# Output stages joined, one projection stage, and softmax denominators added up on POOL, in a hybrid attention and mLSTM layer on eight cores

### What is the reference?

```
h = rmsnorm(x);  aq,ak,av,iq,ik,iw,az, mq,mk,mv,mi,mf,mo,mz = split(h @ w_in)
# attention branch: an indexer scores every key; the best 256 are attended to
scores = sum_h relu(iq_h . ik) * iw_h * scale ; causal ; top 256
p = softmax(q . k / sqrt(128) over the chosen) ; att = (p @ v) * silu(az)
# mLSTM branch (prompt: chunks; decode: one step on a state C, n, m)
C' = a*C + w*(v k^T); n' = a*n + w*k; h = (C q ...)/max(|den|, exp(-m))
mo_ = rmsnorm(h)*ml_norm_w * sigmoid(mo) * silu(mz)
y = rmsnorm(x + concat(att, mo_) @ w_out) * final_norm_w
```

### What does the change do?

**One projection stage.** The entries of planB are appended to planA; the results (MOZ, MQS, MKS, MVS, GS) live through both attentions. The second stage, with its reload of h, goes.

```diff
-                             ("tok", C_IW, 16, "WI", 0, None), ("tok8", C_AK, 512, "srow", 0, None), ("ik", C_IK, 64, "srow", 512, None)]
+                             ("tok", C_IW, 16, "WI", 0, None), ("tok8", C_AK, 512, "srow", 0, None), ("ik", C_IK, 64, "srow", 512, None),
+                             ("tok8", C_MQ, 512, "MQS", 0, None), ("tok8", C_MK, 512, "MKS", 0, None),
+                             ("tok8", C_MV, 512, "MVS", 0, None), ("tok8", C_MV + 512, 512, "MVS", 512, None), ("tok8", C_MI, 8, "GS", 0, None),
+                             ("tok", C_MO, 512, "MOZ", 0, AF.Sigmoid), ("tok", C_MO + 512, 512, "MOZ", 512, AF.Sigmoid),
+                             ("tok", C_MZ, 512, "ztmp", 0, AF.Silu), ("tok", C_MZ + 512, 512, "ztmp", 512, AF.Silu)]
```

```diff
+                    TI = (0, 2, 4, 6, 7, 5, 3, 1)
+                    NKB = [4 * t + 4 for t in TI]
...
                             def front(i, kvh, kb):
+                                n = TURN[i, kvh, kb]
-                                w.wait_ge(eb_w, F)
+                                w.wait_ge(eb_w, n - 1)
...
-                                e.matmul(PB[6][:, 0:512], lhsT=Vsb[:, kb, kvh * 128:(kvh + 1) * 128], rhs=PT[:, F % 4, :], start=(kb == 0), stop=last)
-                                pv_mm.then_inc(e.matmul(PB[7][:, 0:512], lhsT=ones_bf[:], rhs=PT[:, F % 4, :], start=(kb == 0), stop=last))
+                                pv_mm.then_inc(e.matmul(PB[6][:, 0:512], lhsT=Vsb[:, kb, kvh * 128:(kvh + 1) * 128], rhs=PT[:, F % NPT, :], start=(kb == 0), stop=last))
+                            def weight_sums(g):
...
+                                w.wait_ge(dp_w, FR0[i] + (kvh + 1) * NKB[i])
+                                w.wait_ge(eb_w, n - 1)
+                                qk_mm.then_inc(e.matmul(SBK[n % 2][:, 0:512], lhsT=onesf[:], rhs=dsum[:, g % 2, :], start=True, stop=True))
...
                             def weights(i, kvh, kb):
+                                w.wait_ge(qk_mm, n + 1)
+                                w.wait_ge(pv_mm, F - NPT + 1)
+                                w.wait_ge(dp_w, F - NPT + 1)
+                                eb_w.then_inc(e.activation(PT[:, F % NPT, :], SBK[n % 2][:, 0:512], AF.Exp, scale=SC_ATT))
...
+                            def add_weights(i, kvh, kb):
...
+                                w.wait_ge(eb_w, TURN[i, kvh, kb] + 1)
+                                if kb == 0:
...
+                                    dp_w.then_inc(e.tensor_copy(d, PT[:, F % NPT, :]))
+                                else:
+                                    w.wait_ge(dp_w, F)
+                                    dp_w.then_inc(e.tensor_tensor(d, d, PT[:, F % NPT, :], op=ALU.add))
```

```diff
+                            for g in range(2):
+                                for hh2 in range(2):
+                                    cs = slice(hh2 * 8, hh2 * 8 + 8)
+                                    wo_in[0].then_inc(e.dma_start(out=WoA[:, g, cs, :], in_=w_out_v[:, cs, g * 512:(g + 1) * 512]), 16)
                             new_z.then_inc(e.memset(kg[:, 2, :], 0.0))
```

```diff
+        JOBS = ([(t, g) for t in range(3) for g in (0, 1)] + [(t, g) for t in range(3) for g in (2, 3)] +
+                [(t, g) for t in range(3, NT2) for g in range(4)])
...
+            @block.sync
+                st_in.then_inc(e.dma_start(out=NS[:], in_=st_n), 16)
+                st_in.then_inc(e.dma_start(out=MS[:], in_=st_m), 16)
...
+                mln_in.then_inc(e.dma_start(out=mlnw_bc[:], in_=mlnorm_w.partition_broadcast(128)), 16)
+                for t in range(2):
+                    hm_in[t].then_inc(e.dma_start(out=hml[:, t, :], in_=hml_scr[t]), 16)
+                for t in range(3):
+                    y_in[t].then_inc(e.dma_start(out=ypre[:, t, :], in_=xrows2(t)), 16)
+                st_in.then_inc(e.dma_start(out=CS[:], in_=st_C.rearrange("s h (a p) d -> p (s h a) d", p=128)), 16)
+                f_in.then_inc(e.dma_start(out=fnw_bc[:], in_=fnorm_w.partition_broadcast(128)), 16)
...
+                for t in range(NT2):
...
+                    w.wait_ge(yn_w, t + 1)
...
+                    if 1 <= t and t + 2 < NT2:
+                        w.wait_ge(y_o[(t + 2) % 3], 16 * ((t + 2) // 3))
+                        y_in[(t + 2) % 3].then_inc(e.dma_start(out=ypre[:, (t + 2) % 3, :], in_=xrows2(t + 2)), 16)
...
+            @block.scalar
...
+                turned(0)
+                small_rows()
+                gates()
+                turned(1)
+                rows_out(0, 4)
+                turned(2)
+                rows_out(4, 8)
...
+                for t in range(NT2):
+                    squares(t)
+                    if 4 <= t < NOWN:
+                        state(t - 4)
+                    if 3 <= t + 2 < NOWN:
+                        turned(t + 2)
...
+            @block.vector
...
+                gates()
+                for n, (t, g) in enumerate(JOBS):
+                    add(n)
...
```

More of the change, by code:

```diff
@@ L829, in evacA, with gate_product, after @@
                         return copy(out, tview(pb[:, 0:n]))
+                    def gate_product(e, w, ev_a):
+                        def after(g, table):
+                            if planA[g][3] != "ztmp":
+                                return
+                            off = planA[g][4]
+                            for pg, job, on_act, cnt in table:
+                                if pg == g:
+                                    t = job[1]
+                                    w.wait_ge(ev_a, cnt)
+                                    z_w.then_inc(e.tensor_tensor(MOZ[:, t, off:off + 512], MOZ[:, t, off:off + 512],
+                                                                 ztmp[:, (NT2 * (off // 512) + t) % 2, :], op=ALU.mult))
+                        return after
                     def store_new_rows(e, w, table, ev_a, ev_d):
@@ L881, in merged, with den_due @@
                         return out
+                    GROUPS = [(i, kvh) for i in range(NOWN) for kvh in range(2)]
+                    TURN, n_ = {}, 0
+                    for g_, (i_, kvh_) in enumerate(GROUPS):
+                        for kb_ in range(NKB[i_]):
+                            TURN[i_, kvh_, kb_], n_ = n_, n_ + 1
+                            if kb_ == 2 and g_ > 0:
+                                TURN["den", g_ - 1], n_ = n_, n_ + 1
+                    TURN["den", len(GROUPS) - 1] = n_
+                    SBK = (PB[5], PB[7])
+                    dp_w = sig("dp_w")
+                    def den_due(i, kvh, kb):
+                        return 2 * i + kvh - 1 if kb == 2 and 2 * i + kvh > 0 else None
                     with nc.Block() as block:
@@ L1024, in _ @@
                                     weights(*at_)
[L1025 to L1026 removed]
+                                    if at_[2] == 0 and 2 * at_[0] + at_[1] > 0:
+                                        values_out(2 * at_[0] + at_[1] - 1)
+                                    if den_due(*at_) is not None:
+                                        finish(den_due(*at_))
                                 if i + 2 < NOWN:
                                     drain(CK0[i + 3])
[L1029 removed]
+                            values_out(len(GROUPS) - 1)
+                            finish(len(GROUPS) - 1)
                         @block.gpsimd
@@ L1044, in _ @@
+                            for i, kvh in GROUPS:
+                                for kb in range(NKB[i]):
+                                    add_weights(i, kvh, kb)
+                                    if den_due(i, kvh, kb) is not None:
+                                        finish(den_due(i, kvh, kb))
+                            finish(len(GROUPS) - 1)
                         @block.vector
```

765 lines of the change are left out of this document (383 added, 382 removed).

### What does the profiler show before the change?

One profiled execution on the slowest core, in us unless ns is written; L12 is line 12 of the kernel. 1 busy time (PEld: TensorE's weight loads), 2 busy tenths in 40 slices (PEclk: granted clock), 3 DMA queues, 4 the chain that ended last, 5 costly groups with the idle time before them and its releaser, 6 DMA issues. The chain is left out here.

```text
span 2668.1 us, 29948 instructions; the slowest of 8 cores (2611.6 to 2668.1 us)
## 1 busy us (share of the span) xinstructions
PE 1726.7 (65%) x10429; PEld 797.5 (30%) x10562; DVE 1086.1 (41%) x1889; ACT 869.2 (33%) x1375; POOL 251.1 (9%) x222
## 2 busy tenths in 40 slices
PE   2589989989985599656667776464312138921295
PEld 1244444444443255311112222123312113410142
DVE  1134234334334010068899998602566300025014
ACT  1133233243232001168888994242100001111003
POOL 2000100100101000001000000001023210330000
PEclk9788787787787799858899999896555568955698
DMA  9611111122110644300000000004200295131833
GB/s 167 104 47 62 52 68 56 45 68 68 48 55 37 134 64 64 42 1 1 1 1 1 1 1 1 0 0 82 49 3 8 65 154 88 32 95 40 220 64 142
DMA packets 90572, 148.73 MB, mean 56 GB/s; under 512 B 17065, under 2 KB 75825, under 8 KB 82618
## 3 DMA queue, kind: packets, MB, share of 16 engines
q0 software_dynamic: 64464, 60.54, 15.8%
q1 hardware_dynamic: 25962, 86.27, 9.6%
HBM read 183.96 MB, written 23.35 MB: 78 GB/s over the span
## 5 line engine op out<-in xcount | busy, mean ns | idle before, releaser
L1093 DVE TENSOR_SCALAR_CACHE_REDUCE mbias<-acc,sm 128x512 bf16<-128x512 f32 (+7 forms) x144 | 376.2, 2613 | 17.9 <-DVE sm L1095 0.7
L976 ACT ACTIVATE Rb<-pq 128x1024 bf16<-128x1024 f32 x288 | 287.4, 1043 | 21.1 <-PE pq L919 15.4
L397 PE MATMUL pq<-W_mv,hT 128*128 128x512 bf16 x1023 | 265.2, 419 | 27.0 <-DMA W_mv<-w_in 26.8
L989 ACT ACTIVATE PT<-pq 128x512 bf16<-128x512 f32 x288 | 175.3, 609 | 173.6 <-PE pq L930 170.5
L751 PE MATMUL pq<-hT2a,Wba 128*128 128x512 bf16 (+1 forms) x1152 | 194.0, 332 | 39.3 <-DMA Wba<-w_in 39.3
L929 PE MATMUL pq<-QT,KTI 128*128 128x512 bf16 x254 | 101.5, 399 | 149.6 <-ACT PT L989 92.6
L760 PE MATMUL pq<-Wbb,hT2b 128*128 128x512 bf16 (+1 forms) x642 | 148.3, 392 | 72.9 <-DMA Wbb<-w_in 72.1
L560 DVE CAST Vaug<-pq 128x512 bf16<-128x512 f32 x64 | 44.3, 693 | 328.6 <-PE pq L397 328.6
L397 PEld LDWEIGHTS pq<-W_mv,hT 128*128 128x128 bf16 x1024 | 108.0, 106 | 170.2 <-issue 125.8
L414 PE MATMUL pq<-W_kv,hT 128*128 128x512 bf16 x481 | 127.1, 423 | 20.0 <-DMA W_kv<-w_in 17.6
L751 PEld LDWEIGHTS pq<-hT2a,Wba 128*128 128x128 bf16 x1152 | 98.1, 99 | 135.2 <-issue 48.1
(11 more groups left out here) (370 smaller groups left out, 2336.5 us busy)
## 6 DMA issues: line engine op xcount, KB each, us to landing
xt<-xk SPq DMA_DIRECT2D x32, 1024.0 KB, 5.9
Wbb<-w_in POOLq DMA_DIRECT2D x16, 1024.0 KB, 15.4
Wba<-w_in POOLq DMA_DIRECT2D x14, 1024.0 KB, 14.9
ypre<-xk SPq DMA_DIRECT2D x8, 1024.0 KB, 18.9
Wbo<-w_out POOLq DMA_DIRECT2D x8, 1024.0 KB, 24.0
y_out<-ypre SPq DMA_DIRECT2D x8, 1024.0 KB
h_scr<-hT SPq DMA_DIRECT2D x9, 512.0 KB, 2.7
hT2a<-h_scr SPq DMA_DIRECT2D x9, 512.0 KB, 12.9
```

The costliest lines, as they stand in the source:

```text
L397: ins = e.matmul(PB[4][:], lhsT=hT[:, T % 2, c, :], rhs=W_mv[:, c, q * 512:(q + 1) * 512], start=(c == 0), stop=(c == NCH - 1))
L976: relu_w.then_inc(e.activation(Rb[:, (U // 4) % 2, p % 4, :], PQ[U % 2][:], AF.Relu))
L989: eb_w.then_inc(e.activation(PT[:, F % 4, :], PB[5][:, 0:512], AF.Exp, scale=SC_ATT))
L1093: step(e.tensor_scalar(mbias[ab][:, 0:NK], A, sm[:, 3:4], 0.0, op0=ALU.is_ge, op1=ALU.add, accum_out=sm[:, 4:5]))
```

### How long did it take before?

| | us |
|---|---|
| median of 3 runs (2674.34 to 2688.99) | 2674.51 |
| profiled execution, its own time | 2669.79 |
| its span, first to last instruction, slowest core | 2668.1 |
| spans of the 8 cores | 2611.6 to 2668.1 |
| mean granted PE clock, the two dies | 0.798, 0.810 |
| PE / DVE / ACT / POOL busy | 1726.7 / 1086.1 / 869.2 / 251.1 |

### Faster or slower?

The kernel now needs 4.7% less time.

The changed kernel takes 2549.7 us (median of 4 runs, 2548.4 to 2563.2), the kernel before 2677.5 (4 runs, 2674.3 to 2689.0): ratio 0.953, 95% interval 0.948 to 0.958. The forecast was 2515 us; the time is 35 above it. That is within the full range (2450 to 2575), but 5 us above the forecast's own range (2485 to 2545), and nearest to the 2551 of rival C. The profiled execution took 2548.4 us, its span is 2546.9 (core 2, as before). In some executions one die is granted a lower clock and the time is longer; ratios compare only executions without this.

The account below looks back on a forecast made before the run. Bounds: DVE's selections in the prompt attention, barrier-separated stages behind the decode attention. Projections -31, attention -5, decode attention +11, final stage -132 give -157, span 2511; with profiling allowances 2515 us, own range 2485 to 2545, full range 2450 to 2575.

Parts of the forecast that it names:

- rival C: Final stage: DVE or the loads hold it to S+230, S being its start; total 2551 us; chance 0.10.
- A: Prompt attention: POOL's adds cost the DVE chain nothing, POOL binds behind the largest tile; total 2463 us; chance 0.25.
- B: Prompt attention: updates wait longer, or POOL waits for DVE too, 137 us in place of 73; total 2570; chance 0.15.
- D: Prompt attention: POOL's chain of dependent adds bounds all of it; at 3.0 us a block, total 2785; chance 0.03.
- E: Final stage: no overlap, ACT's order holds PE tile after tile; total 2660 us; chance 0.02.
- The prediction's own sign of being wrong: Wrong if a POOL add takes over 1.5 us, or PE waits over 20 us behind job 2 of the final stage.
- The term of five loads: Joined projections: five 2.1 MB loads before the first full tile, 14.6 us each at 144 GB/s, 73 in all; tiles start at 1193.
- The price of 0.20 us for each us of POOL: Prompt attention: threshold updates on DVE wait for POOL operations; 362 us of POOL put 73 us more on the chain.
- (c): Prompt attention: two logit banks let logits be computed during an exp; ACT alone would take some 0.65 us a block.
- Midway: Decode attention: 4.2 MB of weights ahead of the gathers take 15 to 20 us, first gather at 29: +11, ends 3 and 20.
- that waits for DVE, and DVE for all five state loads: Final stage: the gates' Exp waits for 9.4 MB of loads until S+34, S being its start; job 2 starts at S+39.
- the stalls: Final stage: DVE's 87 us lie under PE's 133 but are crowded in tiles 3 to 6; 13 us allowed.

Follow-up runs that it names:

- third_buffer: Changed kernel with small projection groups placed between full ones and loaded into the empty MOZ as third weight buffer: 2405.8 us, ratio 0.921 to the kernel before.
- update_ts: Changed kernel with the threshold update as a TENSOR_SCALAR with one tensor input instead of two: 2521.4 us, ratio 0.950 to the kernel before; attention 632.5.
- adds_small: Changed kernel with POOL's 272 adds cut to 8 of 512 columns, every instruction and wait kept: attention 609.2 us, 51.9 less.
- sums_pe: Changed kernel with softmax denominators back on PE and one logit bank, new tile order kept: 2553.6 us, ratio 0.958 to the kernel before; attention 661.7.
- woa_late: Changed kernel with the first half of the output weights issued behind the page gathers: 2531.1 us, ratio 0.954 to the kernel before; decode attention 299.4.
- pieces_spread: Changed kernel with the final block's ACT, DVE and PE lists reordered, state updates, transposes and copies spread over jobs: block of 214.7 us, 17.9 less.
- cs_split: Changed kernel with the state load (CS) and fnw_bc issued behind all hml loads, gates no longer waiting for CS: final block 217.6 us, 15 less.

### Why was the prediction right or wrong?

**Which edits gain, and where the time goes:** right in direction at each of the four stages, and wrong in the sizes. The final stage carries the gain, the decode attention pays for the weights, and the adds moved to POOL come back on the bounding DVE chain. But the attention, forecast at next to nothing, gained twice what the projections did. The adds are not free (A), do not cost 137 (B) and do not bind the whole attention (D). Rival C came true, to which the prediction gave 0.10: the final stage lasts 233 for its 230, and the total of 2549.7 is C's 2551, outside the forecast's own range. Its causes were "DVE or the loads": the loads did hold the stage, DVE's work did not. The rest was the order in the engines' lists, which is E's mechanism at a small part of E's size. The prediction's own sign of being wrong, PE waiting over 20 us behind job 2, came true as well: PE is idle in 30 of those 170 us.

**Projections, -31, measured -15:** outside its ends of -20 and -40 (175 GB/s for all five would be -44). The term of five loads was too small. It put 14.6 us on each, from the 144 GB/s of the earlier trace rows; the stretch ran at 124 GB/s, which makes 16.9 of each, and the full tiles started at 1207.6 instead of 1193. third_buffer shows what the step was worth in all: with the loads hidden the stage is 85 us shorter, and the memory to hide them was there. That they were taken as a cost of the change and not as a thing that a free buffer hides is what the prediction overlooked.

**Attention, -5, measured -32:** the contention's mechanism was right (update_ts, adds_small), its size not: 41 for 73. The price of 0.20 us for each us of POOL came from 28 products only; over the 272 adds it was 41 in some 345 us, 0.12. The step from the new order, 16 blocks behind the last selection, was foreseen (31 us, measured 36). What the second bank is worth has no term in the prediction, which names only the faster blocks in (c); sums_pe shows that without it, and without the adds, the chain waits 35.5 us longer for scores. POOL's add took 1.16 us for the 1.35 of the estimate, and 1.29 from start to start.

**Decode attention, +11, measured +20:** right in kind, and at the upper end of 20: the first page came 19.6 us later, as the gathers waited for all of the 4.2 MB (woa_late gives it back). "Midway" had no row behind it; nothing in the trace spoke for interleaving.

**Final stage, -132, measured -94:** two terms failed, by 15 and 25. Job 2 was put at S + 39 and started at S + 54. The cause named was the gates' wait for CS; that was real (S + 43 instead of S + 34), but the later end was SP, held 30 us behind CS's many pieces, with hml(2) behind it. The step "that waits for DVE, and DVE for all five state loads" saw CS as bytes only, and did not count what stood behind it on SP. Then the stalls: 13 us were allowed where 38 came (from job 2 to the last matmul 170, less the 132 of the sum). 30 of them are PE idle; the other 8 are PE busy for longer, at a granted clock of 0.89. The stalls were reckoned as DVE's work against PE's; but DVE was busy in only 88.5 of the 170 us, and most of the idle time came from the order of the lists: PE's state transposes wait 17.8 us in four places for a copy by ACT that stands behind squares, adds and, in tiles 4 to 6, eight updates. pieces_spread gives 18 us back with the same work. The tail, 9, was met (9.3).

The errors of -27 (attention) and +63 (the others) met in the sum. That the 2515 came within 35 us is in part luck: without the attention's unforeseen gain it would have missed by 63.

### What carries over to other kernels?

When an engine's list is joined from several stages, follow each hand-over (DVE to ACT to PE) through what stands ahead of it in that list; small pieces set one or two at a time between the jobs left 15 us a tile, the same pieces in one block made it 21. A load with nothing long computed beside it costs its whole time: look for a buffer that is still empty. A sum that comes out near can hide terms that do not: compare stage by stage, and look at each sign that was named in advance. And an update of one number on a bounding engine can carry a contention of 250 ns, 144 times; here another form of it, with one tensor input, took that away.

### What did the runs show of the hardware that was not expected?

- An issue on SP behind a transfer of 4096 pieces of 512 bytes is held 30.14 us; behind the same 2.1 MB in 128 pieces it takes 0.62. With the same 4096 pieces the hold was 15.02 us later in the block (cs_split) and 5.31 in the kernel before.
- A TENSOR_SCALAR with two per-partition scalars on 128x1 takes 272 to 275 ns beside running POOL adds; a SCALAR_TENSOR_TENSOR takes 218 to 1248. A TENSOR_SCALAR on 128x18 rises from a mean of 236 ns to 543.
- ACT's reads of PSUM are slower with two logit banks in turn than with one: Relu of 128x1024 1111 to 1118 ns (changed kernel, with and without POOL's long adds) against 1059 (sums_pe) and 1043 before; exp of 128x512 655 and 658 against 614 and 609. The length of POOL's adds is excluded (adds_small); that the second bank causes it is only argued, as sums_pe changes more than the bank.
